# One core, a diffusion layer: last modulation segment on VectorE, out-projection's second half in quarters

## The edit

- Segment 5 is wholly on DVE: kt 0 to 7 as before; kt 8 to 15 between the evacuation of the out-projection's first half and that of the second, in the units' new order. The 32 matmuls of PE for it are gone; PE adds up the DVE sums after the sixth unit of g = 1.
- The second half runs in quarters: units 0-3 for g = 0, then for g = 1, units 4-7 for g = 0, then for g = 1. The segment's units are loaded four after each four of `w_out`.
- The first eight expert units are issued as the last `w_out` units and the last products release their slots.
- `h2` of g = 0 is transposed after the pass, and ACT alone takes its columns. The small tables are made between the two token blocks. The row of g2 is kept (written to DRAM) before the columns, not after.
- The selection matrix of step 0 is made from the ranks directly, ahead of the step tables; its weighted twin and the normalization of `xres` come after it, while PE gathers.

```diff
-SEG5_DVE = 8
+SEG5_DVE = SEG_UNITS
@@ SP
             wide_pass(wout2, 0, seg=5)
-            wide_pass(wout2, 1024)
-            segment(5, range(SEG5_DVE, KT))
+            for half in range(2):
+                wide_pass(wout2, 1024, range(4 * half, 4 * half + 4))
+                segment(5, range(8 + 4 * half, 12 + 4 * half))
...
+                    elif i < 4:
+                        sp.wait_ge(used, PE_UNITS - 4 + i + 1)
                     elif i < SLOTS:
-                        sp.wait_ge(used, PE_UNITS + i - SLOTS + 1)
+                        sp.wait_ge(g1_acc, G * (2 * SEG_UNITS - 8 + i + 1))
@@ ACT
+            deviation(0)
+            act.wait_ge(seg_dve, 3)
+            keep(3, g2_row)
+            for b in range(4):
+                columns(0, b)
+            deviation(1)
+            logits_out(0)
+            columns(1, 1)
+            columns(1, 3)
+            logits_out(1)
             act.wait_ge(h2_rdy, 2)
...
-            act.wait_ge(seg_dve, 3)
-            keep(3, g2_row)
             act.wait_ge(lmax, 1)
@@ PE
+            for g, u in [(g, 4 * half + i) for half in range(2) for g in range(G) for i in range(4)]:
...
+                if g == 1 and u == 5:
+                    pe.wait_ge(m_ev, 4)
+                    pe.wait_ge(g1_acc, G * (SEG_UNITS + SEG5_DVE))
...
+            h2_transposed(0)
             logits(0)
-            seg_units(3, range(SEG5_DVE, KT))
+            h2_transposed(1)
             logits_folded(0)
-            h2_transposed(1)
             logits(1)
             logits_folded(1)
@@ DVE
             evacuate(0, 0)
             evacuate(0, 1)
+            for kt in range(8, 12):
+                seg_product(kt, PRE_UNITS - 12 - 9, seg5acc, 1)
+            for kt in range(12, 16):
+                seg_product(kt, PRE_UNITS - 4 - 13, seg5acc, 1)
             for g in range(G):
...
+                if g == 0:
+                    dve.wait_ge(g2_sum, 1)
+                    v.tensor_tensor(modrow[:, 3, :], ps[3][:, :], modrow[:, 3, :], ALU.add).then_inc(seg_dve, 1)
+                    tables()
...
             link(v.tensor_copy(cnt, ps[5][:, 32:48]))
+            dve.wait_ge(places_rdy, 1)
+            for g in range(G):
+                last = v.tensor_scalar(sel[:, g, :], places[:, 2 * P:3 * P], rt[:, 7, g * NE:g * NE + 1], None, ALU.is_equal)
+            last.then_inc(st_sel, 1)
...
-            select_next(0)
+            size_at = dve.value_load(steps[0:1, 2, 0:1], min_val=0, max_val=3 * P)
+            for g in range(G):
+                link(v.tensor_scalar(wsel[:, g, :], places[:, bass.ds(size_at, P)], rt[:, 7, g * NE:g * NE + 1],
+                                     rt[:, 5, g * NE:g * NE + 1], ALU.is_equal, ALU.mult))
+            for g in range(G):
+                v.tensor_scalar(xres[:, g, :], xres[:, g, :], small[:, 36 + 2 * g:37 + 2 * g],
+                                small[:, 42 + g:43 + g], ALU.subtract, ALU.mult).then_inc(xn_rdy, 1)
```

More of the change, by code:

```diff
@@ L579, in _, with deviation @@
             broadcast(B2b, 1, mod2_in)
-            for g in range(G):
+            def deviation(g):
                 act.wait_ge(ln_v, g + 1)
@@ L583, in _, with columns, logits_out @@
                                      bias=small[:, 63:64]).then_inc(ln_s, 1)
[L584 to L587, removed]
+            def columns(g, b):
+                act.wait_ge(h2T_ps, 4 * g + b + 1)
+                nc.scalar.copy(hT[:, 4 * b:4 * b + 4, g * P:(g + 1) * P],
+                               ps[H2T_BANKS[b]][:, :].rearrange("p (k t) -> p k t", k=4)).then_inc(h2T_s, 1)
+            def logits_out(g):
                 act.wait_ge(lgT_ps, g + 1)
                 nc.scalar.copy(lgT[:, g, :], ps[4][:, g * P:(g + 1) * P]).then_inc(lgT_rdy, 1)
+            deviation(0)
[8 more added lines that the diff above has]
+            logits_out(1)
             act.wait_ge(h2_rdy, 2)
@@ L962, in h2_transposed @@
                     if g:
-                        pe.wait_ge((h2T_v, h2T_s)[b % 2], b // 2 + 1)
+                        pe.wait_ge(h2T_s, b + 1)
                     for i in range(4):
@@ L971, in logits @@
                     pe.wait_ge(s_wr, 48)
-                pe.wait_ge(h2T_v, 2 * (g + 1))
-                pe.wait_ge(h2T_s, 2 * (g + 1))
+                else:
+                    pe.wait_ge(h2T_v, 2)
+                pe.wait_ge(h2T_s, 4 + 2 * g)
                 for kt in range(KT):
@@ L984, in logits_folded @@
                    start=True, stop=True).then_inc(lg_ps, 1)
[L987 to L1010, removed]
@@ L1011, in _ @@
-            n += PASS_UNITS
+            for g, u in [(g, 4 * half + i) for half in range(2) for g in range(G) for i in range(4)]:
+                unit = n + u + 4 * (u // 4)
+                at = unit % SLOTS
+                pe.wait_ge(slot[at], 16 * (unit // SLOTS + 1))
+                for i in range(2):
+                    kt = 2 * u + i
+                    for hf in range(2):
+                        last = mm(ps[4 + 2 * g + hf][:, :], hT[:, kt, g * P:(g + 1) * P],
+                                  ring[:, at, i * 1024 + hf * BANK:i * 1024 + (hf + 1) * BANK],
+                                  start=(kt == 0), stop=(kt == KT - 1))
+                if g == 0 and u == PASS_UNITS - 1:
+                    last.then_inc(half_out, 1)
+                if g == 1:
+                    last.then_inc(used, 1)
+                if g == 1 and u == 5:
+                    pe.wait_ge(m_ev, 4)
+                    pe.wait_ge(g1_acc, G * (SEG_UNITS + SEG5_DVE))
+                    for h in range(G):
+                        for q in range(NQ):
+                            last = mm(ps[3][seg_slice(q), :], rt[:, h, :], seg5acc[:, h, q * BANK:(q + 1) * BANK],
+                                      start=(h == 0), stop=(h == 1))
+                    last.then_inc(g2_sum, 1)
@@ L1221, in _, with seg_product @@
             made = 0
-            def seg_product(kt, first=2 * SEG_UNITS + PASS_UNITS, acc=segacc):
+            def seg_product(kt, first=2 * SEG_UNITS + PASS_UNITS, acc=segacc, stride=2):
                 nonlocal made
-                unit = first + 2 * kt + 1
+                unit = first + stride * kt + 1
                 dve.wait_ge(slot[unit % SLOTS], 16 * (unit // SLOTS + 1))
@@ L1364, in _ @@
             v.tensor_tensor(modrow[:, 1, :], modrow[:, 1, :], lnrow[:, 1, :], ALU.add).then_inc(row2, 1)
-            for kt in range(SEG5_DVE):
+            for kt in range(8):
                 seg_product(kt, PRE_UNITS - (SEG_UNITS - SEG5_DVE) - 2 * PASS_UNITS - SEG5_DVE, seg5acc)
@@ L1387, in evacuate, with tables @@
                     n += 1
+            def tables():
+                link(v.tensor_tensor(fold, ident[:, 0:TWO], ident[:, TWO:P], ALU.add))
+                for i, size in enumerate((ONE, TWO, P)):
+                    link(v.tensor_copy(places[:, i * P:(i + 1) * P].rearrange("p (a b) -> p a b", b=size),
+                                       iota[:, 0:size].unsqueeze(1).broadcast_to([P, P // size, size])))
+                v.tensor_scalar(places[:, 3 * P:4 * P], iota, float(CAP), None, ALU.add).then_inc(places_rdy, 1)
+                link(v.memset(steps[:, 1, :], 3))
+                link(v.memset(steps[:, 2, :], 3 * P))
+                link(v.memset(steps[:, 3, 0:NE], 1))
+                link(v.memset(steps[:, 3, NE:], 0))
+                link(v.memset(steps[:, 0, :], 0))
+                link(v.tensor_copy(steps[:, 0, 0:NSTEP + 1], const[:, C_EXP:C_EXP + NSTEP + 1]))
             dve.wait_ge(used, PE_UNITS - (SEG_UNITS - SEG5_DVE) - PASS_UNITS)
@@ L1409, in _ @@
                                        pairs(B2b[:, g, :]), ALU.mult, ALU.add).then_inc(h2_rdy, 1)
[L1410 to L1430, removed]
+                if g == 0:
+                    dve.wait_ge(g2_sum, 1)
+                    v.tensor_tensor(modrow[:, 3, :], ps[3][:, :], modrow[:, 3, :], ALU.add).then_inc(seg_dve, 1)
+                    tables()
+            for b in range(2):
+                dve.wait_ge(h2T_ps, 4 + 2 * b + 1)
+                v.tensor_copy(hT[:, 8 * b:8 * b + 4, P:2 * P],
+                              ps[H2T_BANKS[2 * b]][:, :].rearrange("p (k t) -> p k t", k=4)).then_inc(h2T_v, 1)
             f = lambda i: rt[:, i, 0:32]
@@ L1603, in four @@
                 gain_add(t)
-            dve.wait_ge(places_rdy, 1)
             dve.wait_ge(tab_rdy, 1)
-            select_next(0)
+            size_at = dve.value_load(steps[0:1, 2, 0:1], min_val=0, max_val=3 * P)
[5 more added lines that the diff above has]
+                                small[:, 42 + g:43 + g], ALU.subtract, ALU.mult).then_inc(xn_rdy, 1)
             gathered(lambda n: n, 0)
```

## What the kernel has to compute

```python
mod = (cond @ w_mod + b_mod)                       # (2048) x (2048, 12288)
sh1, sc1, g1, sh2, sc2, g2 = jnp.split(mod, 6, axis=-1)
m = mixer(x * (1 + sc1) + sh1)                     # ends in concat(...) @ w_out (2048, 2048)
x = layernorm(ALPHA * x + g1 * m, ln1_g, ln1_b)
f = moe(x * (1 + sc2) + sh2)                       # router: softmax, best group, top-2 of its 4 experts
x = layernorm(ALPHA * x + g2 * f, ln2_g, ln2_b)    # g2 is segment 5 of mod
# an expert: (silu(xb @ w_g[e]) * (xb @ w_u[e])) @ w_d[e], 16 experts, 24 MB each
```

## Baseline

| | |
|---|---|
| time, median of 3 runs | 1604.42 us (1603.78 to 1605.14) |
| the profiled execution's own time, its span | 1606.15 us, 1604.3 us |
| PE, DVE, ACT, POOL busy | 86%, 34%, 8%, 5% |
| moved by DMA, mean rate | 582.49 MB, 363 GB/s |
| chain that ended last: PE, DMA, DVE, issue | 61%, 30%, 3%, 3% |

### Its profile

One profiled execution on the slowest core, in us unless ns is written; L12 is line 12 of the kernel. 1 busy time (PEld: TensorE's weight loads), 2 busy tenths in 40 slices (PEclk: granted clock), 3 DMA queues, 4 the chain that ended last, 5 costly groups with the idle time before them and its releaser, 6 DMA issues.

```text
span 1604.3 us, 17095 instructions
## 1 busy us (share of the span) xinstructions
PE 1376.4 (86%) x6756; PEld 616.3 (38%) x6757; DVE 549.1 (34%) x948; ACT 127.4 (8%) x201; POOL 73.9 (5%) x22
## 2 busy tenths in 40 slices
PE   4999999999999967598677688897999877899975
PEld 2334444344544444243133143243453332454434
DVE  2014489963365255113121121231113221202315
ACT  0001201103300000001000000000000000000000
POOL 1000000440000007000000000000000000000000
PEclk9899999999999978899797899999999987999976
DMA  9999778656898499999999999999979999988992
GB/s 371 388 379 327 278 285 309 223 199 244 366 391 336 157 396 407 410 381 424 423 424 423 423 423 424 423 423 423 423 290 401 424 424 423 423 366 346 407 423 93
DMA packets 107044, 582.49 MB, mean 363 GB/s; under 512 B 13875, under 2 KB 16171, under 8 KB 47996
## 3 DMA queue, kind: packets, MB, share of 16 engines
q1 hardware_dynamic: 96640, 562.07, 86.9%
q10 hardware_dynamic: 10364, 19.90, 3.3%
HBM read 578.72 MB, written 3.21 MB: 363 GB/s over the span
## 4 chain that ended last, share of the span: by engine, by line
PE 61%; DMA 30%; DVE 3%; issue 3%; ACT 1%; POOL 1%; SPq 1%; DVEq 0%; ACTq 0%; POOLq 0%
PE bank L738 21%; PE bank L1062 12%; DMA late<-in_w_e_up_dram 10%; PE bank L1075 8%; DMA late<-in_w_e_gate_dram 7%; PE bank L1039 6%; DMA late<-in_w_e_down_dram 5%; PE bank L994 3%; DMA ring<-in_w_e_gate_dram 3%; DMA ring<-in_w_mod_dram 3%; DMA ring<-in_w_e_up_dram 2%; PE bank L1102 1%; PE bank L673 1%; PE bank L1136 1%; PE bank L1150 1%
## 5 line engine op out<-in xcount | busy, mean ns | idle before, releaser
L738 PE MATMUL bank<-ring,hT 128*128 128x512 f32 x768 | 340.6, 603 | 3.6 <-ACT hT L450 2.3
L1062 PE MATMUL bank<-ring,work 128*32 128x512 f32 (+2 forms) x1024 | 197.5, 651 | 59.7 <-DMA ring<-in_w_e_up_dram 16.7
L738 PEld LDWEIGHTS bank<-ring,hT 128*128 128x128 f32 x768 | 147.4, 194 | 190.3 <-issue 188.0
L1039 PE MATMUL bank<-const,arena 128*128 128x128 f32 x1088 | 138.4, 289 | 10.5 <-DVE work L1514 10.5
L1039 PEld LDWEIGHTS bank<-const,arena 128*128 128x128 f32 x1088 | 133.7, 204 | 26.9 <-issue 15.4
L1062 PE MATMUL bank<-work 128*32 128x512 f32 (+2 forms) x512 | 106.1, 696 | 29.9 <-DMA work<-in_w_e_up_dram 15.4
L1062 PEld LDWEIGHTS bank<-ring,work 128*32 128x32 f32 (+2 forms) x1024 | 56.6, 129 | 184.0 <-issue 116.4
L1267 DVE SCALAR_TENSOR_TENSOR arena<-work,late,arena 128x256 f32<-128x256 f32 x240 | 96.0, 480 | 0.0
L1075 PE MATMUL bank<-ring,arena 128*32 128x512 f32 (+2 forms) x512 | 89.1, 595 | 0.0
L1233 DVE SCALAR_TENSOR_TENSOR work<-ring,late,work 128x2048 f32<-128x2048 f32 x30 | 69.1, 2349 | 21.4 <-DMA ring<-in_w_mod_dram 21.4
L1526 DVE COPY work<-bank 128x512 f32<-128x512 f32 x68 | 47.0, 691 | 80.7 <-PE bank L1039 80.7
(11 more groups left out here) (261 smaller groups left out, 955.2 us busy)
## 6 DMA issues: line engine op xcount, KB each, us to landing
ring<-in_w_mod_dram SPq DMA_DIRECT2D x96, 1024.0 KB, 9.5
ring<-in_w_e_gate_dram SPq DMA_DIRECT2D x64, 1024.0 KB, 16.0
ring<-in_w_e_up_dram SPq DMA_DIRECT2D x64, 1024.0 KB, 18.1
ring<-in_w_e_down_dram SPq DMA_DIRECT2D x64, 1024.0 KB, 25.9
ring<-in_w_in_dram SPq DMA_DIRECT2D x40, 1024.0 KB, 5.5
work<-in_w_e_gate_dram SPq DMA_DIRECT2D x32, 1024.0 KB, 25.8
work<-in_w_e_up_dram SPq DMA_DIRECT2D x32, 1024.0 KB, 26.4
work<-in_w_e_down_dram SPq DMA_DIRECT2D x32, 1024.0 KB, 22.7
```

The costliest lines, as they stand in the source:

```text
L738: last = mm(ps[bank[k]][:, :], hT[:, kt, g * P:(g + 1) * P], ring[:, n % SLOTS, i * 1024 + hf * BANK:i * 1024 + (hf + 1) * BANK], start=(k ...
L1039: last = mm(ps[4 + kt // 4][:, (kt % 4) * P:(kt % 4 + 1) * P], h2[:, g, kt * P:(kt + 1) * P], sel[:, g, :], start=(g == 0), stop=(g == 1))
L1062: last = mm(ps[bank][at:at + rows, :], XT[:, kt, 0:rows], w[:, k * 1024 + hf * BANK:k * 1024 + (hf + 1) * BANK], start=(i < 2 and k < chai ...
```

## Expected

The prediction took the order of VectorE and TensorE, through the gather and GpSimd's scaling, to set the end. Its terms, 7.3 - 3.3 - 1.1 = 2.9 us later at the gather, gave 1607.3 us, range 1601.5 to 1612.5.

## Measured

The kernel needs nearly the same time, 0.21% more.

The changed kernel takes 1607.75 us (median of 11 runs, 1607.28 to 1609.86) against 1604.44 us before in the same runs; the ratio is 1.0021, with a 95% interval of 1.0012 to 1.0030. The profiled execution has a span of 1605.8 us.

What follows compares the result with a forecast made beforehand.

Steps and rivals of the forecast that it cites:

- The loss: VectorE's queue up to the second normalized block: ready at 581.1 us against 573.85, 7.3 us later.
- the first of the late units: Segment's last four weight units: first landed at about 540 us, an estimate; four products then end near 558.7.
- The gains: Between the second normalized block and the gather: 3.3 us saved by the selection, about 1.1 us by the exponential.
- The selection: Before step 0: selection from the ranks starts TensorE's gather about 0.6 us after 591.42 instead of at 595.34, 3.3 us saved.
- Freeing the exponential: Before the gather: the exponential no longer stands behind the g2 row and the tables, about 1.1 us saved.
- One for one to the end: From the gather on: 2.9 us later there, and GpSimd's scaling and everything behind it follow by the same amount.
- The way to the other side: Step 0: transfers, not the chain, set it; earlier expert units return about 7 us, near 1600; faster by over 0.2%: 0.22.

## Looking back

### Why the prediction was right

The forecast was 1607.3 us; 1607.75 us was measured, 3.3 us slower than before.

**The main cause, stated outright.** The change moves eight products of the modulation segment to VectorE, and the last four (kt 12 to 15, that is, its last four k tiles of 128 rows; 18.2 us) stand in front of the normalization of both token blocks. Their weights land only from 540.6 us on, since their slots come behind the last `w_out` units; VectorE waits 9.15 us for them, and then has work without a break until 580.9 us, when the second normalized block is ready, 7.1 us later than before. With those products cut to 32 of their 2048 columns and the same bytes loaded, the block was ready at 572.5 us and the kernel took 1601.18 us, 6.6 us less. That cut also removes TensorE's stop for the products and lets expert weights go out sooner; with these two alone (TensorE's sum moved behind the pass) the kernel took 1608.33 us, no less, so the products on VectorE are the cause. The part of the change that helps, the selection of the first expert step made straight from the ranks, with its weighted twin and the normalization of `xres` moved behind it, is worth 3.6 us by itself (1601.01 us on the kernel before, which took 1604.59 us) and is outweighed: without it the changed kernel took 1611.34 us.

**The loss: right, term by term.** The forecast had the first of the late units landed at about 540 us and the products ended near 558.7; it was 540.6 and 558.8. The 540 us, on which the rest of the sum stands, was an estimate given without its working. It had 9.8 us for each token block and 2.8 us for the g2 row and tables between them; it was 9.8 and 2.6. It had the second block ready at 581.1; it was 580.9.

**The gains: right in size, with a cost beside them that was put at nothing.** The selection was put at 3.3 us; the stretch from the ranks to the gather (TensorE's matmuls that pick the first expert's tokens) fell from 3.92 us (591.42 to 595.34) to 0.53 us (597.93 to 598.46), so 3.4 us. Freeing the exponential from the g2 row and the tables was put at 1.1 us; from the start of the router's last matmuls to the exponential it fell from 2.84 us (580.22 to 583.06) to 1.77 us (587.80 to 589.57), so 1.1 us. But all together the way from the block to the gather fell by 3.9 us, from 21.4 to 17.5: the transposes at its head took 3.67 us at a granted clock of 0.50 instead of 3.15 us at 0.59, where TensorE had stood idle 7.38 us before them instead of 1.68. The forecast had no term for these 0.5 us.

**One for one to the end: right in the times, with a detour that the forecast did not have.** The gather came 3.1 us later (forecast 2.9). It then ran 9.97 us instead of 8.85, at a granted clock of 0.50 and then 0.85 instead of 0.56 and then 1.00, so GpSimd's scaling began 4.2 us later, a further 1.1 us for which the forecast had no term; in the profiled execution 1.7 us of that came back in step 0, where TensorE ran a stretch of transposes and gather matmuls in 7.2 us at a clock of 0.76 instead of 8.8 us at 0.61, and so the refill of the ring was issued 2.5 us later (648.2 against 645.7). In the traces of all the other runs that stretch took 8.8 us, among them that with TensorE's sum moved behind the pass (clock 0.61), whose time of 1608.33 us differs by 0.6 us, within the spread of the runs. So the 1.7 us are left as one execution's, and how 4.2 us at GpSimd became 3.3 us in the time stays open; the profiled execution of the kernel before was itself 1.7 us above its median (1606.15 us), so the two traces lie only 1.5 us apart at the end. That the gather's start carries to the end was tested both ways: 4.0 us sooner on the kernel before gave 3.6 us, and 3.15 us later on the changed kernel cost 3.6 us.

**The way to the other side did not happen.** The forecast's strongest rival was that the transfers set step 0, so that expert units issued sooner would give back about 7 us. With TensorE's stop inside the pass removed they went out about 9 us sooner than in the changed kernel, and the time was 1608.33 us: the engines of the transfers then stood idle for part of 575 to 595 us instead (busy share 0.64, against 1.01 in the changed kernel). The sixteen buffers are full or waiting for the second block, and more cannot be loaded before step 0 uses them.

### What to carry to other kernels

Work taken off an engine that has slack and given to the engine on which the next result waits costs time as soon as it outlasts what that result waited for before, even when it fills an idle hole of the transfers: here 18.2 us of products, begun when their weights had landed, made the result 7.1 us later. Ask first what stands behind the moved work in that engine's queue. Filling a hole in a transfer stream did not pay here, because the buffers behind it could not be emptied sooner, and the hole reappeared where the ring was full. When a change has several parts, price each on the chain by itself: here one part alone would have been 3.6 us faster.

### What the hardware showed that was not expected

A transfer share of 1.00 or 1.01 over a stretch did not mean that nothing could be gained there: the kernel before moved 404 to 408 GB/s at that share, and with the gather 4 us sooner 409 to 421 (one execution each).

TensorE's wait of 5.89 us for the products cost more than itself: the sum behind it took 3.64 us, at a granted clock of 0.50 (the level of 1.2 GHz), where it took 1.92 us without the wait, at 1.00. Windows of the changed kernel, then of the one with the sum behind the pass:

```profile
558.90:562.50 3.60, 3.55 (x16) 0.68 (x16) 3.46 (x6) 0.00 (x0) 0.00 (x0) 0.50 0.02 5
```

```profile
560.40:562.30 1.90, 1.90 (x17) 0.42 (x16) 1.83 (x4) 0.00 (x0) 0.00 (x0) 1.00 0.97 254
```

It did not reach the end here, since VectorE was later still.

VectorE's selection of the next step stood still beside GpSimd in every run. In the kernel before, the two forms took 0.48 and 0.60 us for a pair ahead of step 0; beside GpSimd's scaling the same pairs took:

```profile
611.74 5.35 DVE L1512 TENSOR_SCALAR const<-const,rt 128x128 f32 x2 [1.18 <-issue]
617.00 9.03 DVE L1514 TENSOR_SCALAR work<-const,rt 128x128 f32 x2
```

GpSimd's first two groups run from 607.91 to 625.9, and VectorE's selection ends with them, at 626.0. The Trainium skill, "SBUF — State Buffer", section "Who interferes with whom", says that VectorE and GpSimd share one pair of ports as an exclusive lock held for a whole instruction, and that a `tensor_scalar` can take it; the trace agrees, with 9.03 us for two operations that take 0.60 us alone.

That selection is not the wait that ends last in step 0, though. In the kernel before, the gather behind it was done at 631.4 us, and TensorE then waited another 4.39 us, for ScalarE's copy. ScalarE loads the g2 row into the buffers that GpSimd's first two groups read, so it issued those loads at 625.98, when they were done; its first instruction in the loop over the steps began at 633.81, and 5.1 us between are time in which the profile shows nothing that it waited for. In the other five traces the same way took 7.8 to 8.6 us. So step 0 hangs on GpSimd through ScalarE's queue first; no run changed that, and what the 5 us are is not shown.
